# A two-layer decoder step with experts: square roots on ScalarE, and the residual of the last row tiles added on TensorE

**Profiler page.** How to read it: one execution, slowest core, us unless ns; L and a number is a source line. 1 busy time by engine, 2 the same in 40 slices (tenths; PEclk the granted TensorE clock), 3 DMA queues, 4 the chain that set the end, 5 groups by cost and what they waited for, 6 DMA issues and landing times.

```text
span 1425.8 us, 20335 instructions
## 1 busy us (share of the span) xinstructions
PE 1352.9 (95%) x8720; PEld 905.6 (64%) x8720; DVE 537.9 (38%) x1152; ACT 221.6 (16%) x383; POOL 143.6 (10%) x148
## 2 busy tenths in 40 slices
PE   7999999999999999999899999989999999999996
PEld 6888876555565555666378887656555555566652
DVE  5667675411211111132346878551211111113317
ACT  1000013000000000100135564220010000010012
POOL 0000000100110011121010000011000110012201
PEclk9999999999999999999999999999999999999998
DMA  9930268999999999999993113699999999999985
GB/s 268 301 114 0 85 270 309 392 423 421 425 422 426 426 422 423 425 422 423 366 321 114 59 60 120 278 351 423 414 423 425 426 422 424 424 425 421 424 361 185
DMA packets 98544, 472.88 MB, mean 332 GB/s; under 512 B 16607, under 2 KB 51423, under 8 KB 63629
## 3 DMA queue, kind: packets, MB, share of 16 engines
q1 hardware_dynamic: 82509, 449.74, 78.1%
q0 software_dynamic: 11520, 15.52, 3.1%
q10 hardware_dynamic: 4424, 6.30, 1.5%
HBM read 468.77 MB, written 27.32 MB: 348 GB/s over the span
## 4 chain that ended last, share of the span: by engine, by line
PE 70%; DMA 4%; issue 3%; ACT 3%; DVE 2%; POOL 0%; POOLq 0%; DVEq 0%; ACTq 0%
PE ps L1088 28%; PE ps L1124 16%; PE ps L717 8%; PE ps L1055 6%; PE ps L1044 3%; DMA ring<-in_moe_w_down 3%; PE ps L820 2%; PE ps L1066 1%; PE ps L1112 1%; ACT A L1443 1%; PE ps L1104 1%; PE ps L837 1%; PE ps L1220 1%; DMA yrows<-A,Bt 1%; PE ps L871 1%
## 5 line engine op out<-in xcount | busy, mean ns | idle before, releaser
L1088 PE MATMUL ps<-ring,A 128*64 128x256 f32 x4096 | 457.3, 380 | 7.1 <-issue 2.7
L1088 PEld LDWEIGHTS ps<-ring,A 128*64 128x64 f32 x4096 | 327.5, 137 | 146.5 <-issue 38.3
L1124 PE MATMUL ps<-ring,A 128*64 128x512 f32 x1024 | 237.0, 604 | 27.4 <-issue 25.8
L2011 DVE TENSOR_TENSOR A<-A,ps 128x256 f32<-128x256 f32 x64 | 26.9, 421 | 563.0 <-ACT A L1431 563.0
L1124 PEld LDWEIGHTS ps<-ring,A 128*64 128x64 f32 x1024 | 77.1, 138 | 141.7 <-issue 137.1
L717 PE MATMUL ps<-A,ring 128*128 128x260 f32 x576 | 130.5, 388 | 3.4 <-DMA ring<-in_a_w_in 3.4
L717 PEld LDWEIGHTS ps<-A,ring 128*128 128x128 f32 x576 | 111.0, 193 | 21.0 <-issue 3.6
L649 POOL DMA_INDIRECT A<-x,idx x42 | 43.6, 1039 | 654.4 <-PE ps L1044 604.1
L1055 PE MATMUL ps<-C,Bt 104*64 104x512 f32 x400 | 95.5, 619 | 0.0
L1431 ACT ACTIVATE A<-ps 128x256 f32<-128x256 f32 x64 | 24.6, 384 | 415.5 <-PE ps L1088 406.2
L2014 DVE COPY A<-ps 128x256 f32<-128x256 f32 x64 | 27.2, 424 | 116.7 <-PE ps L1112 116.7
(11 more groups left out here) (289 smaller groups left out, 1218.4 us busy)
## 6 DMA issues: line engine op xcount, KB each, us to landing
ring<-in_moe_w_gate SPq DMA_DIRECT2D x62, 2048.0 KB
ring<-in_moe_w_up SPq DMA_DIRECT2D x60, 2048.0 KB
ring<-in_moe_w_down SPq DMA_DIRECT2D x60, 2048.0 KB
ring<-in_a_w_in SPq DMA_DIRECT2D x24, 512.0 KB, 14.9
ring<-yrows SPq DMA_DIRECT2D x10, 1024.0 KB, 8.9
ring<-in_moe_w_up SPq DMA_DIRECT2D x8, 1024.0 KB, 37.8
ring<-in_moe_w_down SPq DMA_DIRECT2D x8, 1024.0 KB
ring<-in_b_w_in SPq DMA_DIRECT2D x8, 1024.0 KB
```

Of the source, the lines that this page charges most:

```text
L1088: mm = pe.matmul(ps[hf * ROWS:(hf + 1) * ROWS, 3, u * FH:(u + 1) * FH], xgT[:, k, :], ring[:, slot, col:col + FH], start=(k == 0), stop=(k ...
L1124: mm = pe.matmul(ps[nh * ROWS:(nh + 1) * ROWS, 2, :], hidT[:, at:at + ROWS], ring[:, slot, m * D + nh * 512:m * D + (nh + 1) * 512], start ...
L2011: tt(gated, gated, ps[:, 3, FH:2 * FH], ALU.mult).then_inc(ready, 1)
```

**Starting point.**

| | us |
|---|---|
| three runs | 1427.58, 1427.6, 1423.12; median 1427.58 |
| span of the profiled execution | 1425.8 |
| the profiled execution's own time | not listed apart; it is one of the two near 1427.6, since 1423.12 is under its span |
| TensorE busy | 1352.9 (95%) |
| TensorE weight loads | 905.6 (64%) |
| VectorE busy | 537.9 (38%) |
| ScalarE busy | 221.6 (16%) |
| GpSimd busy | 143.6 (10%) |
| all transfers | 472.88 MB, mean 332 GB/s |

**Task.**

```python
def layer_norm(x, g, b):
    mu = jnp.mean(x, axis=-1, keepdims=True)
    var = jnp.mean(jnp.square(x - mu), axis=-1, keepdims=True)
    return (x - mu) * lax.rsqrt(var + LN_EPS) * g + b

for i in range(DEPTH):
    yp, ... = mixer_i(xp, ...)
    xp = layer_norm(ALPHA * xp + yp, ln1_g[i], ln1_b[i])
    mp = hier_moe(xp, ...)          # 32 experts, the best 2 of one group of 8, weighted
    xp = layer_norm(ALPHA * xp + mp, ln2_g[i], ln2_b[i])
```

**Patch.** The power is gone from GpSimd. ScalarE takes the square root of the variance (`Sqrt`, in the last stages with epsilon as its bias) and VectorE the reciprocal of it before it uses it. So that the root's table is there in time, ScalarE takes a root of a constant once before the first square of layer 0 and once behind the last Silu of each layer.

In the last stage of layer 1 the residual is no longer added by VectorE: `add_residual` multiplies `xk[i]` by the identity into the banks of the tile's sum, two products of 104x512 in each tile. Tile 1's pair stands in expert 31, ahead of the turning of its hidden rows, tile 0's behind expert 31, the others at the start of their tile. ScalarE copies the sum from PSUM into `xk[i]` and takes its total (`total`, `z_ok`). Three pairs of banks take turns. Of the chosen rows, VectorE now adds both of tile 0 and one of tile 2, where it was both of tile 0 and one of tile 1.

Smaller edits: the semaphores `lt_dve` and `lt_act` are one, and the zeroed rows and a new constant count into `consts`.

```diff
-ON_TENSOR = ((0, 1, 1, 1, 1), (0, 1, 2, 2, 2))
+ON_TENSOR = ((0, 1, 1, 1, 1), (0, 2, 1, 2, 2))
+TAIL_BANK = (5, 0, 3)
...
+def sum_bank(l, i):
+
+    return TAIL_BANK[i % 3] if l else SUM_BANK[i % 2]
...
-                pool.wait_ge(var_ok, l + 1 + l * NT)
-                pool.tensor_tensor(stat[:, 3, :], stat[:, 2, :], half_neg[:, :], ALU.pow).then_inc(rstd_ok, 1)
...
-                for i in range(NT):
-                    pool.wait_ge(var_ok, n2 + i + 1)
-                    pool.tensor_tensor(stat[:, 3, i:i + 1], stat[:, 2, i:i + 1], half_neg[:, :1],
-                                       ALU.pow).then_inc(rstd_ok, 1)
-                    if l == 0:
+                if l == 0:
+                    for i in range(NT):
                         normal(i)
...
+                def add_residual(i):
+
+                    if i == 0:
+                        pe.wait_ge(bc_ok, 4 * (DEPTH + 1))
+                    if i in (0, 2):
+                        pe.wait_ge(res_ok, 1 + i // 2)
+                    if i >= 3:
+                        pe.wait_ge(z_ok, i - 2)
+                    for nh in range(2):
+                        pe.matmul(ps[:TT, sum_bank(l, i) + nh, :], ident[:TT, :TT], xk[i][:, nh * 512:(nh + 1) * 512],
+                                  start=True, stop=False)
...
+                    elif e == END and l == 1:
+                        add_residual(1)
...
                 def add_rows(i):
                     pe.wait_ge(rows_in_sb[i], 16 * (l + 1))
-                    if i >= 2:
+                    if l == 0 and i >= 2:
                         pe.wait_ge(mean_ok, NT * l + i - 1)
                     for nh in range(2):
                         for k in range(ON_TENSOR[l][i]):
                             c = k * NT + i
-                            pe.matmul(ps[:TT, SUM_BANK[i % 2] + nh, :], scaled_ident[:, c, :] if c < 9 else last_ident,
-                                      picks[l][i][:, k, nh * 512:(nh + 1) * 512], start=(k == 0), stop=False)
+                            pe.matmul(ps[:TT, sum_bank(l, i) + nh, :], scaled_ident[:, c, :] if c < 9 else last_ident,
+                                      picks[l][i][:, k, nh * 512:(nh + 1) * 512], start=(l == 0 and k == 0), stop=False)
 
                 def add_end(i):
                     for nh in range(2):
                         r = slice(nh * ROWS, (nh + 1) * ROWS)
-                        mm = pe.matmul(ps[:TT, SUM_BANK[i % 2] + nh, :], endT[r, i * TT:(i + 1) * TT], yo[END % OUT_BUFS][r, :],
-                                       start=(ON_TENSOR[l][i] == 0), stop=True)
+                        mm = pe.matmul(ps[:TT, sum_bank(l, i) + nh, :], endT[r, i * TT:(i + 1) * TT], yo[END % OUT_BUFS][r, :],
+                                       start=(l == 0 and ON_TENSOR[l][i] == 0), stop=True)
                     mm.then_inc(last_mm, 1)
 
                 pe.wait_ge(diag_ok, l + 1)
+                pe.wait_ge(endT_ok, l + 1)
                 if l == 1:
-                    pe.wait_ge(bc_ok, 4 * (DEPTH + 1))
-                pe.wait_ge(endT_ok, l + 1)
+                    add_residual(0)
                 pe.wait_ge(y_act[l], NE)
                 add_end(0)
+                if l == 1:
+                    for i in range(1, NT):
+                        if i > 1:
+                            add_residual(i)
+                        add_rows(i)
+                        add_end(i)
+                    continue
                 add_rows(1)
...
+                if l == 0:
+                    act.wait_ge(consts, CONSTS)
+                    step(act.activation(act_tmp[:, :], eps[:, :], ACT.Sqrt))
...
+                act.wait_ge(var_ok, l + 1)
+                act.activation(stat[:, 2, :], stat[:, 2, :], ACT.Sqrt).then_inc(rstd_ok, 1)
...
+                    if e == END:
+                        step(act.activation(act_tmp[:, :], eps[:, :], ACT.Sqrt))
...
+                def total(i):
+                    act.wait_ge(last_mm, NT * l + i + 1)
+                    b0 = sum_bank(l, i)
+                    act.activation(xk[i].rearrange("r (a b) -> r a b", a=2), ps[:TT, b0:b0 + 2, :], ACT.Copy,
+                                   accum_out=stat[:, 0, i:i + 1]).then_inc(z_ok, 1)
...
+                    act.wait_ge(sq2_ok, NT * l + i + 1)
+                    act.activation(stat[:, 2, i:i + 1], stat[:, 6, i:i + 1], ACT.Sqrt, bias=eps[:, :]
+                                   ).then_inc(rstd_ok, 1)
...
-                    if i >= 2:
-                        into_xT(i - 2) if l == 0 else result(i - 2)
-                for i in range(NT - 2, NT):
-                    into_xT(i) if l == 0 else result(i)
+                if l == 1:
+                    total(0)
+                    for i in range(NT):
+                        if 0 < i < NT - 1:
+                            total(i + 1)
+                        spread(i)
+                        if i == 0:
+                            total(1)
+                        if i >= 2:
+                            result(i - 2)
+                    result(NT - 2)
+                    result(NT - 1)
+                else:
+                    for i in range(NT):
+                        spread(i)
+                        if i >= 2:
+                            into_xT(i - 2)
+                    for i in range(NT - 2, NT):
+                        into_xT(i)
 
...
                 dve.wait_ge(rstd_ok, l + 1 + l * NT)
+                step(dve.reciprocal(stat[:, 3, :], stat[:, 2, :]))
                 stt(stat[:, 4, :], stat[:, 0, :], -1.0, stat[:, 3, :], ALU.mult, ALU.mult).then_inc(norm_ok, 1)
...
                 def last_expert(i):
                     dve.wait_ge(last_mm, NT * l + i + 1)
                     z = xk[i].rearrange("r (a b) -> r a b", a=2)
-                    b0 = SUM_BANK[i % 2]
+                    b0 = sum_bank(l, i)
                     step(stt(z, ps[:TT, b0:b0 + 2, :], 1.0, z, ALU.mult, ALU.add, accum_out=st(0, i)))
                     tsc(st(1, i), st(0, i), -1.0 / D, ALU.mult)
                     tsc(st(5, i), st(0, i), -1.0 / (32 * D), ALU.mult).then_inc(mean_ok, 1)
 
-                def variance(i):
-                    dve.wait_ge(sq2_ok, NT * l + i + 1)
-                    tsc(st(2, i), st(6, i), LN_EPS, ALU.add).then_inc(var_ok, 1)
+                def mean(i):
+                    dve.wait_ge(z_ok, i + 1)
+                    tsc(st(1, i), st(0, i), -1.0 / D, ALU.mult)
+                    tsc(st(5, i), st(0, i), -1.0 / (32 * D), ALU.mult).then_inc(mean_ok, 1)
 
                 def scaling(i):
                     dve.wait_ge(rstd_ok, n2 + i + 1)
+                    step(dve.reciprocal(st(3, i), st(2, i)))
                     tt(st(4, i), st(1, i), st(3, i), ALU.mult).then_inc(norm_ok, 1)
...
                 def affine(i):
                     dve.wait_ge(rstd_ok, n2 + i + 1)
+                    step(dve.reciprocal(st(3, i), st(2, i)))
                     dve.wait_ge(dev_ok, i + 1)
                     stt(xk[i], picks[l][i][:, 1, :], st(3, i), shift, ALU.mult, ALU.add).then_inc(x_done2, 1)
 
                 def chosen(i, k):
                     dve.wait_ge(rows_in_sb[i], 16 * (l + 1))
-                    step(stt(xk[i], picks[l][i][:, k, :], wts[:, k * NT + i:k * NT + i + 1], xk[i], ALU.mult, ALU.add))
-
-                chosen(0, 1)
-                chosen(0, 0)
-                chosen(1, 1)
-                for i in range(NT):
-                    last_expert(i)
-                    if l == 0:
+                    return stt(xk[i], picks[l][i][:, k, :], wts[:, k * NT + i:k * NT + i + 1], xk[i], ALU.mult, ALU.add)
+
+                step(chosen(0, 1))
+                if l == 0:
+                    step(chosen(0, 0))
+                    step(chosen(1, 1))
+                    for i in range(NT):
+                        last_expert(i)
                         if i + 2 < NT:
-                            chosen(i + 2, 1)
-                            variance(i)
+                            step(chosen(i + 2, 1))
                         if i >= 2:
                             into_xT(i - 2)
-                        if i + 2 >= NT:
-                            variance(i)
                         scaling(i)
-                    else:
-                        deviation(i)
-                        variance(i)
-                        if i >= 1:
-                            affine(i - 1)
-                if l == 0:
                     into_xT(NT - 2)
                     into_xT(NT - 1)
                 else:
+                    chosen(0, 0).then_inc(res_ok, 1)
+                    chosen(2, 1).then_inc(res_ok, 1)
+                    for i in range(NT):
+                        mean(i)
+                        deviation(i)
+                        if i >= 1:
+                            affine(i - 1)
                     affine(NT - 1)
```

More of the change, by code:

```diff
@@ L45 @@
 NOROW = 4096
-CONSTS = 18
+CONSTS = 20
 NODEST = 8192
@@ L454, in build @@
         diag_ok = sem("diag_ok")
```

(4 more changed lines are left out.)

44 lines of the change are left out of this document (20 added, 24 removed).

**Outcome.** New time over old: 1.0052, so slower.

The changed kernel takes 1432.64 us (median of four runs, 1431.59 to 1433.66) where the kernel before, run beside it, takes 1426.76 (1423.12 to 1427.6). The ratio is 1.0052, 95% interval 1.0037 to 1.0067, so 5.3 to 9.6 us slower. A second comparison on another chip gave 1.0055 (1.0038 to 1.0072). The medians themselves lie nearer together, 5.9 us apart in the first comparison and 7.5 in the second; the ratios stand for 7.4 and 7.8 us, and the intervals hold both readings. The sign and the range of the prediction hold; 4.5 us were forecast and 5.9 to 7.8 measured.

A forecast was written before the change was run, and what follows sets the result against it. TensorE was taken to pace the kernel's last stage, with VectorE following. The terms -1.2 - 1.2 + 6.8 + 0.1 summed to +4.5 us on 1427.6, so 1432.1 us, 0.3% slower, range 1427.0 to 1436.0.

The forecast's parts named there:

- Norm, -1.2: Norm ahead of the experts: ScalarE's root replaces GpSimd's power, 0.6 us sooner in each layer, -1.2 us in all.
- End of layer 0, -1.2: End of layer 0: root replaces power and VectorE's addition goes, so the last turn starts 1.2 us sooner; bounds 0.4 and 1.6.
- The ring: End of layer 0: VectorE, ScalarE, GpSimd, VectorE in turn, 3.79 us per row tile, forecast to fall to 3.4.
- the rival in which they are lost: Gains of norm and layer 0 do not arrive, as weights keep their own time: +6.9 us, 1434.5 us; 17%.
- Table loads, 0: ScalarE: four more table loads of 1.28 us, all covered by its gaps, nothing paid; 1.5 us each without those covers.
- Last stage on TensorE, +6.8: End of layer 1: ten residual products cost 8.5 us, less holes of 0.93 and 0.79: +6.8 us (4.0 to 7.5).
- the hole of the gated rows: TensorE's 0.93 us wait for gated hidden rows before layer 1's last stage, which tile 1's residual was to fill.
- the "wrong if" line on a wait for `res_ok`: Last stage of layer 1: a wait of TensorE for z_ok or res_ok was listed among signs of a wrong forecast.
- Behind TensorE, +0.1: From TensorE's end in layer 1: chain to last scaling 0.1 us less, bunched stores 0.2 more: +0.1 us (-0.9 to +1.6).
- the paragraph on GpSimd's power: End of layer 1: removing the 1.53 us power frees only 0.4 us; booking 1.3 by row length would give +3.3 in all.
- VectorE paces: Rival, layer 1's last stage: VectorE is the bound, so moving the sum gains 6.4 us: -8.8, 1418.8 us; 7%.
- The hole closes: Rival, expert 31 of layer 1: TensorE's 2.35 us stop behind the overflow branch and 1.9 us go: +0.3, 1427.9 us; 18%.

The follow-up runs named there:

- the delay experiment: Ten more reciprocals on VectorE in each layer's norm, added to the changed kernel with its residual given back to VectorE: 1428.33 us, ratio 1.0022 to the kernel before.
- the two halves: Changed kernel with residual given back to VectorE: 1420.18 us, ratio 0.9969; kernel before with only TensorE's residual and ScalarE's total: 1434.41 us, 1.0069.

**Why the prediction came out as it did.**

*Norm, -1.2.* Between the two profiles -0.58 and -0.49, the 0.6 that was forecast, and the delay experiment shows that VectorE's time there reaches the end: 4.4 us were put in, and 6.6 to 7.6 came out. But the term is too small by what was not in the trace of before: in two of three traces with powers the wait in layer 0 is followed by half speed, and then the root saves 2.1 us there. With the mean of the three (14.13 us against 12.50) an estimate of the term is -1.6 - 0.5 = -2.1.

*End of layer 0, -1.2.* Measured -1.21. The ring came at 3.46 us, forecast 3.4. The gains arrive: in ten traces with roots on ScalarE and no delay expert 31 of layer 1 starts between 1373.45 and 1377.53 us, in three with the powers on GpSimd between 1377.48 and 1379.58. The two ranges touch only in the changed kernel's first trace, which has lost the 3.4 us at half speed by then. With the delay experiment that puts the rival in which they are lost out.

*Table loads, 0.* The four stand at 184.21, 245.84, 697.62 and 1386.97 us, 1.28 us each, and behind the last activation that each serves ScalarE is idle for 3.8 to 6.1 us before its next work on the path (191.82, 252.91, 702.88 and 1392.91). Right.

*Last stage on TensorE, +6.8.* Price and covers are right: 0.80 us for tile 1's residual in the hole of the gated rows, 5.15 for tiles 2 to 4, and 6.5 or 7.1 in all between executions of one kind. What failed in this term is the sentence that the chosen rows of tile 0 are there a microsecond before TensorE asks. It was read from an execution with the long hole. With a short one TensorE waits for them, 0.19 us in this kernel and 1.23 in its twin with the stores on SyncE. The kernel before needs no chosen row on TensorE before tile 1, so it turns a short hole into time and the changed kernel does so only in part; the "wrong if" line on a wait for `res_ok` came true.

*Behind TensorE, +0.1.* This is the step that failed. Its chain was right (5.78 us where 5.8 were forecast), but the stores were booked at 0.2 and cost 2.2 (6.61 and 6.62 us from the last scaling to the end in the two traces, 4.38 and 4.47 in the two of before): the sum ended at the last scaling, and what was on the queue then was not laid out. The order on record shows the two stores at the end, and the stretch before it shows that tile 1's stands behind the total of tile 4. One number of the paragraph on GpSimd's power does not follow from its terms: +4.5 less 1.3 is +3.2, or +3.6 if the 0.4 is already in, and not +3.3; nothing else hangs on it.

*Sum.* -2.1 - 1.2 + 6.8 - 0.1 + 2.2 is 5.6 us, and up to about 1 more for the rows in executions with a short hole; the two halves, measured alone, make 5.4. Measured are 5.9 and 7.5 by the medians, 7.4 and 7.8 by the ratios, intervals from 5.3 to 10.3. Up to 2 us of that stay open. A single pair of profiles can't settle them: half speed and the hole move an execution by as much. The first pair differs by only 4.6, because the profile of before had the long hole and that of after the short one (from the start of expert 31 to the end of its gate and up 11.54 us against 8.99). The second trace of before (1421.8 us, short hole, half speed in the norm of layer 0 and in no expert) lies 8.6 below the changed kernel's first. So the near hit of one profile on the other, 4.6 on 4.5, was chance.

*VectorE paces* is out: it waits 3.43 us in tiles 3 and 4 each. *The hole closes*: its length comes and goes in both kernels, so it is no effect of the change.

**What to carry to other kernels.**

Where one engine paces a stage, work taken off the others is worth nothing, and work put on it costs its full price; take from this change the roots and leave the residual where it was. Carry a sum on past the last computation: lay out which transfer is issued when, and what each waits behind in its engine's program. And before a stop that no wait explains, or a group at half speed, enters a forecast, take a second profile of the same kernel.

**What the runs showed of the hardware that was not expected.**

The length of the stop behind the branch in expert 31 of layer 1 changes from run to run: 1.13 to 2.35 us in twelve traces of kernels that have the branch, none in the two without (in layer 0 it is 0.30 to 0.74). In seven of them it is 1.13 to 1.85 us, and the 56 or 57 products behind it take 6.26 to 6.47; in five it is 2.08 to 2.35, and they take 7.86 to 8.16, with a granted clock of 0.50 in the earlier trace rows.

In the norm of layer 0 waits of 1.39 to 1.40 were never followed by that level (ten traces), those of 1.96 to 1.97 in two of three, and one of 3.62 was; in layer 1 waits of 1.88 to 1.89 were not (three traces) and one of 3.61 was. A pause of TensorE can thus cost more than its length: 2.21 us put in came out as 3.85 and 4.90. But a long pause is not the only thing ahead of half speed. The wait of 1.19 or 1.20 us ahead of the first products of the experts was followed by it in one of 28 cases, and the down products of expert 3 in layer 1, behind their usual stop of 0.56 us, took 5.27 to 5.35 us in five of thirteen traces and 3.65 in the others. What tells these executions apart the traces do not show.
